# Router columns held stationary on four column groups, and keys projected first in the second block

## The diff under test

In the router a 32-column slice of the router weights (16 of this feature slice and 16 that belong to the next) is stationary and all tokens stream past it; feature slice k goes to column group k mod 4 of the array, so that the bank holds four partial sums of 32 rows each. They are evicted to `router_part`, and a product with a 0/1 matrix (`fold`) adds the four groups and turns tokens back to partitions. Four or two such products run after the transposes of the first token tile.

In the second layer the keys are projected first, each rotation follows between projections, the key copies come before the values, and the copies `kD` lie in another page.

```diff
-            pe.wait_ge(sem("norm_h"), norm_before(f"norm_e{l}") + KT * (nt // 2))
-            job = ("router", l)
+            job = ("router_part", l)
             b = open_job(job)
-            rw = vec("router_w").rearrange("p (k e) -> p k e", k=KT)
-            for t in range(nt):
-                for k in range(KT):
-                    last = pe.matmul(b[:, t * 16:(t + 1) * 16], H[:, k, t * P:(t + 1) * P], rw[:, k],
-                                     start=(k == 0), stop=(k == KT - 1))
+            at = VEC["router_w"][0]
+            for k in range(KT):
+                j = k % 4
+                pe.wait_ge(sem("norm_h"), norm_before(f"norm_e{l}") + (k + 1) * (nt // 2))
+                last = pe.matmul(b[32 * j:32 * j + 32, 0:w], small[:, at + 16 * k:at + 16 * k + 32], H[:, k, 0:w],
+                                 start=(k < 4), stop=(k >= 4), tile_position=(0, 32 * j))
             close_job(job, last)
...
+                if t == 0:
+                    wait_taken(pe, ("router_part", l))
+                    job = ("router", l)
+                    b = open_job(job)
+                    for t2 in range(nt):
+                        last = pe.matmul(b[:, 16 * t2:16 * t2 + 16], router_part[:, t2 * P:(t2 + 1) * P],
+                                         S("fold", 0, 16), start=True, stop=True)
                     close_job(job, last)
...
-        for c in range(2):
-            project("m2", ("qkv", 0, c), h, KT, 4, NX, norm="norm_m2" if c == 0 else None, per_k=2)
+        name = ("qkv", 0, 2)
+        project("m2", name, h, KT, 2, NTOK, norm="norm_m2", per_k=2)
         pe.wait_ge(sem("ropeC_loaded"), 48)
-        name = ("qkv", 0, 2)
-        project("m2", name, h, KT, 2, NTOK)
-        project_tokens("m2v", name, h, KT, 4, c0=256, n=256)
...
+        project("m2", ("qkv", 0, 0), h, KT, 4, NX, after=between({0: 4, 2: 0}))
+        project("m2", ("qkv", 0, 1), h, KT, 4, NX, after=between({0: 1, 2: 2}))
+        pe.wait_ge(sem("ropeC_done"), 1)
         pe.wait_ge(sem("window_loaded"), 32)
         for kv in range(4):
             job = ("kdup", kv)
             close_job(job, pe.matmul(open_job(job), dup[:, kv % 2], kC[:, kv // 2], start=True, stop=True))
+        project_tokens("m2v", name, h, KT, 4, c0=256, n=256,
+                       after=lambda t: rope_turn(3) if t == 0 else None)
+        pe.wait_ge(sem("ropeC_done"), 5)
```

More of the change, by code:

```diff
@@ L276, in program @@
     sink_up = pages(10, 16, 1280)
-    kD = pages(2).rearrange("p (a t) -> p a t", a=4)
+    kD = pages(12).rearrange("p (a t) -> p a t", a=4)
     probsC = pages(8).rearrange("p (b k) -> p b k", b=4)
@@ L291, in program @@
     rt = pages(9, 1024)
+    router_part = pages(8, 512)
     hidT = pages(9, 1024, 1024).rearrange("p (f m) -> p f m", f=8)
@@ L742, in experts @@
                         last = pe.transpose(b[:, k * P:(k + 1) * P], H[:, 4 * half + k, t * P:(t + 1) * P], ident)
+                    close_job(job, last)
+                if t == 0:
[5 more added lines that the diff above has]
+                                         S("fold", 0, 16), start=True, stop=True)
                     close_job(job, last)
@@ L1029, in _, with rope_turn, between @@
         columns_sum("norm_m2", pages(4, 4096).rearrange("p (k t) -> p k t", k=KT), KT, NTOK)
-        for c in range(2):
-            project("m2", ("qkv", 0, c), h, KT, 4, NX, norm="norm_m2" if c == 0 else None, per_k=2)
+        name = ("qkv", 0, 2)
+        project("m2", name, h, KT, 2, NTOK, norm="norm_m2", per_k=2)
         pe.wait_ge(sem("ropeC_loaded"), 48)
-        name = ("qkv", 0, 2)
-        project("m2", name, h, KT, 2, NTOK)
-        project_tokens("m2v", name, h, KT, 4, c0=256, n=256)
-        for pair in range(5):
+        def rope_turn(pair):
             job = ("ropeC", pair)
             src = qC[:, 2 * pair:2 * pair + 2, :] if pair < 4 else kC[:, :, 0:NX]
[L1039 to L1042, removed]
+            for m in range(2):
+                wait_taken(pe, ("m2", ("qkv", 0, pair // 2), 2 * (pair % 2) + m))
             close_job(job, pe.matmul(open_job(job), rot1, src, start=True, stop=True))
-        pe.wait_ge(sem("ropeC_done"), 5)
+        def between(pairs):
+            return lambda m: rope_turn(pairs[m]) if m in pairs else None
+        project("m2", ("qkv", 0, 0), h, KT, 4, NX, after=between({0: 4, 2: 0}))
+        project("m2", ("qkv", 0, 1), h, KT, 4, NX, after=between({0: 1, 2: 2}))
+        pe.wait_ge(sem("ropeC_done"), 1)
         pe.wait_ge(sem("window_loaded"), 32)
@@ L1531, in experts @@
             shift(f"norm_e{l}", l, 1, w)
+            evac(("router_part", l), router_part[:, 0:w], w)
             b = result(act, ("router", l))
@@ L1618, in _ @@
         shift("norm_m2", 1, 0, NTOK)
+        for m in range(2):
+            evac(("m2", ("qkv", 0, 2), m), kC[:, m])
         for c in range(2):
@@ L1621, in _ @@
                 evac(("m2", ("qkv", 0, c), m), qC[:, 4 * c + m], NX)
-        for m in range(2):
-            evac(("m2", ("qkv", 0, 2), m), kC[:, m])
         for i in range(17):
@@ L2221, in _ @@
         scaled("norm_m2", 1, 0, NTOK)
+        dve.wait_ge(sem("ropeC_loaded"), 48)
+        for pair in (4, 0, 1, 2, 3):
+            src = qC[:, 2 * pair:2 * pair + 2, :] if pair < 4 else kC[:, :, 0:NX]
+            rope(("ropeC", pair), src, cos1, sin1, rope_tmp, "ropeC_done")
+            if pair == 2:
+                dve.wait_ge(sem("window_loaded"), 32)
+                for kv in range(4):
+                    evac(("kdup", kv), kD[:, kv])
         for s in range(4):
             evac(("m2v", ("qkv", 0, 2), s), vC[:, s], NX)
[L2224 to L2230, removed]
         link(dve.tensor_scalar(sink_up, vec("sink"), 64 ** 0.5, None, ALU.mult))
```

## What the kernel has to compute

```python
def routed_moe(h2d, router_w, router_b, w_gate, w_up, w_down):
    aff = jax.nn.sigmoid(jnp.dot(h2d, router_w).astype(F32))      # tokens x 16
    sel = (aff + router_b.astype(F32)).reshape(n_tok, N_GROUPS, EXPERTS_PER_GROUP)
    ...                                    # best group, two experts in it, their weights
    # every expert on its tokens, weighted sum

def odd_layer_mixer(h, hc, w_qkv, w_out, sink, rope, need_ctx):
    p = h @ w_qkv                          # 256 latent tokens: 16 query heads, 4 key, 4 value heads
    ...
    kvc = hc @ w_qkv[:, q_cols:]           # 256 context tokens: keys and values
    q = apply_axial_rope(q, cos, sin)...
    k = apply_axial_rope(k, cos, sin)      # only the latent keys
    ...
    # windowed attention with a sink over context and latent keys, then @ w_out
```

## Where the time went without the edit

| what | value |
|---|---|
| measured time, median of 3 | 2349.97 us (2349.49 to 2352.81) |
| profiled execution: time / span | 2348.94 us / 2347.1 us |
| TensorE matmul busy | 2113.6 us, 90% |
| VectorE busy | 695.2 us, 30% |
| ScalarE busy | 396.6 us, 17% |
| mean granted TensorE clock | 0.948 |

### Its profile

One profiled execution on the slowest core, in us unless ns is written; L12 is line 12 of the kernel. 1 busy time (PEld: TensorE's weight loads), 2 busy tenths in 40 slices (PEclk: granted clock), 3 DMA queues, 4 the chain that ended last, 5 costly groups with the idle time before them and its releaser, 6 DMA issues. The chain is left out here.

```text
span 2347.1 us, 26454 instructions
## 1 busy us (share of the span) xinstructions
PE 2113.6 (90%) x10534; PEld 1163.4 (50%) x10534; DVE 695.2 (30%) x1686; ACT 396.6 (17%) x854; POOL 47.7 (2%) x64
## 2 busy tenths in 40 slices
PE   5987999897899999999497889999999799998997
PEld 2344446765333333444374643333333576677886
DVE  2055106723211111101417421111111588621411
ACT  2024000012111110000205311111111233321101
POOL 0000000001000000000100000000000000000000
PEclk9988999997899999999699979999999899898998
DMA  9650227402699999999420259999999733233240
GB/s 360 223 215 1 72 72 289 193 36 78 259 428 428 427 429 428 427 427 347 171 106 2 73 217 429 429 427 429 428 428 429 280 121 96 99 108 117 72 144 18
DMA packets 114049, 572.94 MB, mean 244 GB/s; under 512 B 6080, under 2 KB 20672, under 8 KB 89264
## 3 DMA queue, kind: packets, MB, share of 16 engines
q1 hardware_dynamic: 105568, 545.57, 58.0%
q0 software_dynamic: 5648, 20.47, 2.4%
q10 hardware_dynamic: 2752, 5.77, 0.6%
HBM read 562.87 MB, written 8.91 MB: 244 GB/s over the span
## 5 line engine op out<-in xcount | busy, mean ns | idle before, releaser
L494 PE MATMUL banks<-pages,weight_ring 128*128 128x256 f32 (+1 forms) x2304 | 603.5, 423 | 10.2 <-DVEq L2267 3.4
L494 PEld LDWEIGHTS banks<-pages,weight_ring 128*128 128x128 f32 x2304 | 441.1, 192 | 170.2 <-issue 115.7
L894 PE MATMUL banks<-weight_ring,pages 128*64 128x512 f32 x1024 | 229.1, 598 | 5.9 <-DMA weight_ring<-in_moe_w_up 5.9
L1541 ACT ACTIVATE pages<-banks 128x512 f32<-128x512 f32 (+1 forms) x149 | 82.2, 572 | 678.2 <-PE banks L993 129.2
L1437 ACT ACTIVATE pages<-banks 128x256 f32<-128x256 f32 (+2 forms) x210 | 89.3, 448 | 622.9 <-PE banks L494 468.1
L845 PE MATMUL banks<-weight_ring,pages 128*64 128x512 f32 x832 | 185.5, 600 | 9.0 <-DMA weight_ring<-in_moe_w_up 3.8
L1749 DVE TENSOR_TENSOR pages<-banks,pages 128x512 f32<-128x512 f32 (+3 forms) x157 | 90.4, 617 | 258.4 <-PE banks L1006 147.6
L1749 DVE TENSOR_TENSOR pages<-pages 128x512 f32<-128x512 f32 (+9 forms) x271 | 163.7, 629 | 8.8 <-DVE pages L1749 2.9
L1749 DVE TENSOR_TENSOR pages<-pages,banks 128x512 f32<-128x512 f32 (+1 forms) x41 | 28.2, 688 | 455.7 <-PE banks L894 220.3
L894 PEld LDWEIGHTS banks<-weight_ring,pages 128*64 128x64 f32 x1024 | 71.5, 137 | 158.4 <-issue 141.7
L993 PE MATMUL banks<-weight_ring,pages 128*64 128x512 f32 x512 | 114.9, 597 | 13.2 <-DVE pages L2170 12.5
(11 more groups left out here) (275 smaller groups left out, 1817.1 us busy)
## 6 DMA issues: line engine op xcount, KB each, us to landing
weight_ring<-in_moe_w_gate SPq DMA_DIRECT2D x64, 2048.0 KB, 17.9
weight_ring<-in_moe_w_up SPq DMA_DIRECT2D x64, 2048.0 KB, 21.2
weight_ring<-in_moe_w_down SPq DMA_DIRECT2D x64, 2048.0 KB, 20.6
weight_ring<-in_ada_w SPq DMA_DIRECT2D x24, 2048.0 KB, 16.2
weight_ring<-in_even_w_in SPq DMA_DIRECT2D x18, 2048.0 KB, 20.1
weight_ring<-in_odd_w_in SPq DMA_DIRECT2D x8, 2048.0 KB, 8.8
weight_ring<-in_odd_w_out SPq DMA_DIRECT2D x6, 2048.0 KB, 8.2
weight_ring<-in_odd_w_qkv SPq DMA_DIRECT2D x3, 2048.0 KB, 10.5
```

Of the source, the lines that this page charges most:

```text
L494: last = pe.matmul(b[:, 0:w], s[:, k, m * P:(m + 1) * P], src(k)[:, t0:t0 + w], start=(k == 0), stop=(k == nk - 1))
L894: last = pe.matmul(b[64 * a:64 * a + 64], xg[:, par, k, 64 * half:64 * half + 64], w_[:, k, 512 * a:512 * a + 512], start=(half == 0 and k ...
L1541: act.activation(dst, banks_mem[:, use(l, job)[0], 0:n], func).then_inc(moe_taken(l, job, 0)[0], 1)
```

## Forecast, written ahead of the run

The prediction saw TensorE's router matmuls bounding the first expert stage and TensorE's wait for VectorE's rotations the second block. Gains of 9.5, 3.8 and 14 us sum to 27.3, less about 2: 2324.5 us, range 2319 to 2332.

## Measured

The edit saved 1.2% of the run time.

The changed kernel takes 2319.61 us (median of 4 runs, 2317.9 to 2323.52) against 2349.73 us for the kernel before in 4 runs. The medians differ by 30.1 us. The ratio is put at 0.9878, with a 95% interval of 0.9865 to 0.9891; the two medians alone give 0.9872, inside it.

A forecast was written before the change was run, and what follows sets the result against it.

The forecast's parts named there:

- both mechanisms: Routers: column-group products run during the norm, 9.5 and 3.8 us earlier; second block: no wait before key copies, 14 us.
- Three terms: Gains forecast at the first router, 9.5 us, the second router, 3.8 us, and the second block, 14 us.
- First router: First expert stage: products end near 557.7, transposes 1.5 us, folding about 0.43 us each; sigmoid near 561.1, 9.5 us earlier.
- Second router: Second router, half as wide: 1351.14 plus 0.5, 1.6 and 0.9 us; sigmoid near 1354.4 instead of 1358.2, 3.8 us.
- Column groups beside each other: First router: groups run simultaneously, so only the last 512-column product, about 0.9 us, follows the last normed slice.
- Second layer: Second block: keys first, rotations between projections, no wait left; scores near 1230.2 instead of 1244.28, 14 us earlier.
- the wide key product keeps pace with the norm: Second block: the wide key product follows the norm's slices and ends near 1174.1.
- the forecast distance: Second block, norm to first scores: scores start near 1230.2 instead of 1244.28, 14 us earlier.
- The ranking products: First stage: TensorE idles before them and runs them at a lower clock; about 2 us taken off, an estimate.
- The expert stages pass an earlier start on: Expert stage, DMA share 0.96: its stream waits for the first freed ring slot, so an earlier start shifts it whole.
- The feared other side: TensorE-bound stages: granted clock falls as TensorE rests less; about 1.3% loss gives 2356 us; chance of slower 0.02.

## Looking back

### Why the prediction was right, and where it missed

The forecast was 2324.5 us in a range of 2319 to 2332, and the kernel takes 2319.61 us. The direction and both mechanisms held, but the result lies only 0.6 us inside the lower end of the range. Three terms were mis-sized, all through TensorE's clock: 1.4 and 0.8 us too small in the routers, 2.6 us too large in the second layer, so they nearly cancelled, which is luck. A fourth gain of 2.8 us was not in the sum at all.

The main cause of the 30.1 us gained is that two waits on the path were removed. In the second layer the rotations on VectorE now run beside the projections, so TensorE's idle 8.61 us before the key copies are gone, and the copies, no longer behind a pause, take 3.60 instead of 5.08 us. The distance from the norm to the first scores fell from 78.8 to 67.3 us. With the keys projected first but the rotations left behind all projections, it stayed at 78.9 us, with an 8.60 us wait, and the kernel took 2348.51 us, 0.9997 of the kernel before. In the routers the products run during the norm in four column groups, so the sigmoid stands 10.05 us behind the norm's first step in the first stage instead of 20.9. With the router's new form alone the kernel took 17.4 us less than before, and with the second layer's new order alone 15.3 us less.

**First router, 9.5 us forecast, 10.9 found.** The term was too small. The prediction priced the transposes and the folding at the pace of the old records, 0.19 to 0.216 us each. That was the pace of a clock at half speed:

```profile
556.80:570.40 13.60, 13.60 (x64) 13.60 (x65) 0.00 (x0) 1.22 (x1) 0.00 (x0) 0.50 0.00 1
```

This is the window of the kernel before over its router products: TensorE had been idle for 7.09 us ahead of them and was granted 0.50 throughout, which is 1.2 of its 2.4 GHz. In the changed kernel TensorE works during the norm and is granted 1.00 from 557.2 to 562.0 us, so a transpose or folding record takes 0.12 to 0.14 us. With the column-group products held back until the norm had ended, 3.3 of the 10.9 us were lost; with the old products kept and TensorE given work during the norm, 2.6 us were won.

The Trainium skill, in "TensorE: Matmul & The Clock Gate", section "What's actually happening", says that the throttled state is the default and that activity releases it. The trace agrees in part: the clock was 0.50 after the idle norm before and 1.00 after a norm filled with products. But it stayed at 0.50 through the 13.60 us in which the old products ran back to back, so here these products did not release it.

**Second router, 3.8 us forecast, 4.6 found** (the sigmoid stands 6.3 us behind the norm's first step instead of 10.9). The cause and the sign of the miss are the same: the granted clock was 1.00 from 1329.7 us on, and eight transposes took 1.09 us where 1.6 us had been allowed. The forecast's own terms add up to 1354.1 us; it said 1354.4.

**Column groups beside each other.** That the four groups run at the same time held. Held back behind the norm, eight 512-column products took 3.64 us at half clock, where two of the key products, one after the other, take 3.4 us at that clock (1.7 us each). The Trainium skill's page "TensorEngine Tiling (Array Packing)", section "When to Use Tiling", names this move, swapping the stationary and the streaming side when the streaming side is only 32 wide, with column tiling by 4. The trace agrees: one after the other, eight such products would take about 13.6 us at 1.7 us each, an estimate, and 3.64 us is 3.7 times less.

**Second layer, 14 us forecast, 11.4 found.** The step that failed is that the wide key product keeps pace with the norm. It nearly does so at the full clock, where a 512-column product takes 0.86 us against a slice every 0.81 us. But TensorE idled for 1.60 us ahead of it, the granted clock was 0.50 until about 7 us behind the norm's first step, and each product took 1.7 us until then. The first key tile was evicted 11.4 us behind the norm's first step and not some 9. With four throwaway products put into the two gaps the clock stayed at 1.00, the tile was out after 8.65 us, and the scores came 64.6 us behind the norm, the forecast distance.

**The ranking products, 2 us given back.** The prediction took 2 us off because TensorE would idle before these products and then run them at a lower clock. This held: TensorE idles for 3.58 us before them, and their 28 records took 6.2 us (565.41 to 571.57) at a granted clock of 0.50, instead of 4.3 us before.

**The expert stages pass an earlier start on.** This held too. From the first router's norm to the second layer's norm the changed kernel takes 9.9 us less, and the sigmoid's gain less the ranking's loss is 9.0, although the DMA share in the stage is 0.96. The stream starts again when an expert frees the first slot, and that moment moved: the first weights of the stage are asked for at 598.77 us instead of 608.81.

**The term that was missing.** The prediction put nothing behind the second expert stage. There TensorE's wait ahead of the first projection of the final stack fell from 3.42 to 0.67 us. Every result takes the next of eight accumulator banks and waits until that bank's last result is done with, and the final stack's projections start anew at bank 0. Before, the last norm's own product had come to lie in bank 0, so the first projection had to wait for the whole norm; the router's extra result moved that product to another bank. The wait was 3.4 us in all three kernels without the extra result and 0.7 us in all five with it, one of which kept the old router's products as well.

**The sum.** The forecast gain was 25.5 us. The traces show 9.9 + 11.4 + 6.3 us in the three stretches that the change touches, and 2.8 us of this wait: 30.4 us. Of the 6.3 us the second router explains 4.6; the cause of the other 1.7 us stays open. With the old router the same stretch took 501.9, 501.6 and 499.3 us in three kernels, so it may be spread.

The feared other side, a granted clock that falls because TensorE rests less, did not come: its mean went from 0.948 to 0.956, and it was 0.97, 1.00 and 0.94 in the first expert stage, the second and the final stack, before and after alike.

### What to carry to other kernels

Before a record's time is used as a price, read the granted clock of its stretch: the same transposes cost 0.19 us at half clock and 0.12 us at full clock, and a change that fills the pause ahead of them moves them from one to the other. A small product that waits for a whole norm can be turned so that it takes each slice as it comes; here it then hid behind the norm, and what followed ran at the full clock. Where one engine's chain of small steps (here five rotations of 2.4 us) stands between two blocks of products, spread it between the products as soon as its inputs exist; reordering the products alone gave nothing. Where banks are handed out in turn, one more result shifts those behind it: look for waits that appear or vanish in code that was not touched, before calling the difference spread.

### What the runs showed of the hardware that was not expected

- Being busy in the profile did not keep the clock. The old router's 128x16 products ran back to back for 13.60 us at 0.50 without the clock rising. Started at 1.00 they fell to 0.58 and then 0.50 within 7 us while TensorE counted as fully busy. Column-group products of 512 columns, started at 0.50, were followed by a clock of 1.00.
- In the changed kernel the clock was 1.00 until 1155.1 us, 0.56 in the pause of 1.5 us that follows, and 0.50 behind it; TensorE had also idled for 2.18 us shortly before. With those two gaps filled by four products it stayed at 1.00.
- Between executions in which the wait ahead of the final stack was the same 0.7 us, the identical code from the last norm to the end still differed by up to 4.5 us (495.1 and 499.6), and TensorE's busy time for the same 2416 records by 3.5 us (463.3 and 466.8). That is as large as some of the terms above, so those are read from stretches of the trace and not from the time.
